# A transposed low-rank part whose shift comes as a column, and 34 identity products ahead of the first keys

## The chip, the cores and the metric

The kernel runs on all eight cores of one Trainium2 chip, with one launch and no exchange between the cores. The time is that of the slowest core, in device microseconds (us). Each core has a TensorE for products (PE in the profile), whose clock is granted at one of two levels, 1.2 or 2.4 GHz; a VectorE (DVE), a ScalarE (ACT) and a GpSimd (POOL); and SyncE (SP), which issues nearly all transfers here in one order.

## What is computed

One layer over 2048 tokens of width 1024, cut to what the change touches (the attention branch, the gates, the merge and the last normalisation are left out):

```
shift, scale, gate = split(silu(c) @ ada_w + ada_b, 3)
h = rms_norm(x, g_norm) * (1 + scale) + shift
kb, za = h @ w_in[:, keys], h @ w_in[:, low_rank]      # 256 and 16 columns
log_alpha = log_sigmoid(za @ w_alpha + b_alpha) / 16
state: S_c = diag(prod alpha) S_{c-1} + sum_s (k_s * prod_{j>s} alpha_j) v_s^T   # chunks of 64 tokens
ob_t = q_t^T S_chunk(t)
```

## The kernel before

**Tiling.** The sequence is cut into 16 blocks of 128 tokens, taken backwards in pairs. Each core owns two blocks of output and gets the state at its beginning by a scan over the 14 blocks ahead of them. For each block s, TensorE makes the 256 keys and the 16 low-rank columns (272 columns together, `KZ`) from the block's columns of x and the key weights. The factor 1 + scale is put into the weights (`wkz_f`, written by ScalarE slice by slice as the tiles of `ada_scale` arrive), the RMS factor `rs` is applied to a block's result, and the shift's part is one row `kz_row`, the same for all tokens, which is added to it.

**The start.** `spread_c` (line 611) spreads silu(c) over all partitions with eight fp32 products against the identity. Blocks 0 to 3 are made in plain fp32 by `first_keys` (line 603, each product is two records in the trace), and `column_sums` (line 620) takes their sums of squares with products of one moving column against ones. TensorE's order is: slices 0 to 3 of block 0, the sums of block 0, slices 4 and 5 of block 0, slices 0 to 5 of block 1, the sums of block 1, slices 6 and 7 of both, then blocks 2 and 3 each with their sums. `key_shift` (line 627) makes the shift's row in two halves of four slices, with the products of block 4 (`keys`, lines 573 to 575, three passes of split numbers) between them. Its slices wait for `shift`, which VectorE works out from the tiles of `ada_shift` (line 1005, `shift_of`) as they arrive.

**From the key row to the scan.** ScalarE copies the row out (line 1617, `kzrow_ready`). VectorE reads blocks 0 and 1 with it (`keys_read`, line 1116). TensorE transposes their 16 low-rank columns (`za_transpose`, line 640). ScalarE and VectorE split the result into a high and a low part (lines 1572, 1574 and 1120), and `decay_logits` (line 649) multiplies it with `w_alpha`. ScalarE and VectorE take the logarithms (lines 1581 to 1583 and 1129) and split them (lines 1590 and 1134). In `scan_step(0)` TensorE makes block 5, then `decay_sums` (line 673), the transposes of the next pair, and after ScalarE's exponential and VectorE's weighting of the keys the first `outer` product (line 690). Later steps have the same order, with two blocks of keys in each.

**RMS factors.** `seed_first` on ScalarE and `rms_first` on VectorE work out `rs` for the first four blocks together, when all four sums are there.

**Banks.** The column sums and the decay sums are in bank 4 (`c_acc`); the shift's row, the transposed low-rank part and the logits are in bank 7 (`z`); blocks 0 to 3 are in banks 0 to 3, later blocks in banks 5 and 6 by turns. **Queues.** Each engine works through its own instructions in the order written out by hand; SyncE's order of transfers is written out as well.

Of the kernel before, what the change touches and what calls it, by code (L numbers as in the profile page):

```python
# [14 lines left out]
P = 128  # L15
D = 1024
# [42 lines left out]
TABLES = dict(mod_b=24, norm_g=8, head_g=1, c=KB, ident=P, later=P, upto=P, suffix=P, chunks=2, dist=2 * WIN, valid=BLOCKS)  # L59
TABLES_FIRST = 24 + 8 + 1 + KB + P  # L60
# [19 lines left out]
def build(nc, ada_t, x_rows, x_cols, x_own, wkz_in, w_in, w_alpha, sinks, final_g,  # L80
# [167 lines left out]
    for name, n in TABLES.items():  # L248
# [15 lines left out]
    eps_col = cell(1)  # L264
    assert used[0] <= 280, used
# [5 lines left out]
    ps_p = (ps_x, ps_o)  # L271

    sem = nc.alloc_semaphore
    names = """first_loaded consts_loaded wkz_loaded xo_loaded final_loaded res_loaded stored
        tanh_c c_two_ready c_full_row c_ready c_kept_ready c_late_ready cols_squared cols_summed scale_summed shift_summed gate_summed gscale_ready shift_ready wkz_hi_ready wkz_f_ready wkz_ready kzrow_full kzrow_ready
# [13 lines left out]
     tanh_c, c_two_ready, c_full_row, c_ready, c_kept_ready, c_late_ready, cols_squared, cols_summed, scale_summed, shift_summed, gate_summed, gscale_ready, shift_ready, wkz_hi_ready, wkz_f_ready, wkz_ready, kzrow_full, kzrow_ready,  # L289
# [26 lines left out]
    def logits(p):  # L316

        return z
# [94 lines left out]
    with block:  # L413
# [154 lines left out]
        def _(pe):  # L568
# [46 lines left out]

            def column_sums(s):

                pe.wait_ge(cols_squared, s + 1)
                for k in range(KB):
                    last = mm(c_acc[:, s:s + 1], xr_raw[:, 4 + s % 2, k * P:(k + 1) * P], ones[:, 0:1], start=k == 0, stop=k == KB - 1)  # L620
                last.then_inc(cols_summed, 1)

            def key_shift(ks):

                for k in ks:
                    pe.wait_ge(shift_ready, k + 1)
                    last = mm(z[:, :KZ], shift[:, k:k + 1].to_broadcast([P, P]), wkz_raw[:, k, :], start=k == 0, stop=k == KB - 1)  # L627
                    if k == KB - 1:
                        last.then_inc(kzrow_full, 1)

            def za_transpose(p):
                pe.wait_ge(kz_ready, 2 * p + 2)
                if p == 0:
                    pe.wait_ge(kzrow_ready, 1)
                else:
                    pe.wait_ge(la_ready, p)
                if p == 4:
                    pe.wait_ge(rsrow_ready, 1)
                for i in range(2):
                    last = nc.tensor.transpose(logits(p)[0:RANK, i * P:(i + 1) * P], kz_of(2 * p + i)[:, 256:KZ], ident)  # L640
                last.then_inc(zaT_full, 1)
# [10 lines left out]
            def decay_sums(p):  # L652
# [5 lines left out]
                if p:  # L658
                    pe.wait_ge(c_read, p)
                else:  # L660
                    pe.wait_ge(rs_ready, 1)
# [31 lines left out]
            def rms_rows():  # L693

                pe.wait_ge(rs_ready, RMS_ORDER.index(OWN) + 2)
# [224 lines left out]
            spread_c()  # L920
            first_keys(0, range(0, 4))
# [8 lines left out]
            column_sums(2)  # L930
            first_keys(3)
# [6 lines left out]
            za_transpose(0)  # L938
# [37 lines left out]
        def _(dve):  # L976
# [55 lines left out]
            def rms(p, order, sums_of, n=2):  # L1032

                these = slice(2 * p, 2 * p + n)
                y, m, t = rs[:, these], rs_m[:, :n], rs_t[:, :n]
                dve.wait_ge(seed_ready, order)
                link(V.tensor_scalar(m, sums_of[:, these], 1.0 / D, EPS, ALU.mult, ALU.add))
# [33 lines left out]
            def rms_first():  # L1071

                dve.wait_ge(cols_summed, FIRST)
                rms(0, 1, c_acc, FIRST)
                dve.wait_ge(rs_ready, 1)

            def rms_pair(p):
                order = RMS_ORDER.index(p)
                dve.wait_ge(xr_squared, 2 * order + 2)
                rms(p, order + 2, ssq_x)  # L1080
                dve.wait_ge(rs_ready, order + 2)
# [14 lines left out]
            shift_of(0)  # L1096
            shift_of(1)
# [14 lines left out]
            rms_first()  # L1112

            def keys_read(s):
                dve.wait_ge(acc_full, s + 1)
                V.scalar_tensor_tensor(kz_of(s), key_bank(s)[:, :KZ], rs[:, s:s + 1], kz_row[:], ALU.mult, ALU.add).then_inc(kz_ready, 1)

            def low_rank(p):
                dve.wait_ge(zaT_hi_ready, 2 * p + 1)
                V.tensor_tensor(zaT[LOW_RANK_AT[1]:LOW_RANK_AT[1] + RANK, p % 2, :], logits(p)[0:RANK, 0:2 * P],  # L1120
# [357 lines left out]
        def _(act):  # L1478
# [45 lines left out]
            def rms_seed(p, sums_of, n=2):  # L1524

                these = slice(2 * p, 2 * p + n)
                link(A(root[:, these], sums_of[:, these], ACT.Ln, scale=1.0 / D, bias=eps_col))
                A(rs[:, these], root[:, these], ACT.Exp, scale=-0.5).then_inc(seed_ready, 1)

            def seed_first():  # L1530
                act.wait_ge(cols_summed, FIRST)
                rms_seed(0, c_acc, FIRST)

            def seed_pair(p):
                act.wait_ge(xr_squared, 2 * RMS_ORDER.index(p) + 2)
                rms_seed(p, ssq_x)
# [32 lines left out]
            def low_rank_high(p):  # L1569

                act.wait_ge(zaT_full, p + 1)
                A(zaT[0:RANK, p % 2, :], logits(p)[0:RANK, 0:2 * P], ACT.Copy).then_inc(zaT_hi_ready, 1)
# [49 lines left out]
            square(5)  # L1622
            weights(0)
            low_rank_high(1)
            seed_pair(2)
# [204 lines left out]
def shape_constants(core):  # L1830
# [15 lines left out]
    return ident, later, upto, suffix, chunks, dist, valid  # L1846
# [44 lines left out]
```

## Time and profile before

| what | us |
|---|---|
| three runs: median (lowest to highest) | 346.95 (346.09 to 347.53) |
| the profiled execution | 349.54 |
| its span, on the slowest core (core 5) | 347.7 |
| spans of the cores | 340.6 to 347.7 |
| TensorE busy on core 5 | 313.0 (90% of the span) |
| VectorE, ScalarE, GpSimd busy | 214.8, 169.3, 28.1 |
| moved by transfers | 62.48 MB |

Times in the rows are counted from the first instruction of the core they belong to; where none is named, this is core 5. TensorE is busy nearly throughout, but the start, up to some 64 us, has idle stretches and stretches at the lower clock. A wait of an engine is put down to what released it.

### The profile page before, as it was taken

Reading aid. Unit: us, or ns where it says so; the run is one execution under the profiler, and the core shown is the slowest. Engines: PE = TensorE matmul, PEld = TensorE weight load, DVE = VectorE, ACT = ScalarE, POOL = GpSimd, SP = SyncE. Lnnn points to the kernel's source line nnn. Section 1 sums busy time; section 2 is a strip of 40 time slices with the busy share of each in tenths; the row PEclk is TensorE's granted clock in tenths of the full one; section 3 lists DMA queues with packets and bytes.
Section 4 is the critical chain, followed back from the end, with each engine's and each line's share of the span. In section 5 each row is a group of like instructions: output and inputs, shape, how many; then the busy total and the mean of one; then the engine's idle time right before and its main releaser. Section 6 shows DMA issues by size and latency. Waiting matters only on the chain.

```text
span 347.7 us, 5151 instructions; the slowest of 8 cores (340.6 to 347.7 us)
## 1 busy us (share of the span) xinstructions
PE 313.0 (90%) x1990; PEld 262.8 (76%) x1990; DVE 214.8 (62%) x452; ACT 169.3 (49%) x314; POOL 28.1 (8%) x29
## 2 busy tenths in 40 slices
PE   4099996899999999999999897799999996999991
PEld 4088895485857668577998685778999996999791
DVE  2558465465667677925675777849775514655845
ACT  3243315574784663727535655235535534434412
POOL 0000000000000000000001111000000000577121
PEclk9999998999999999999999999999999998999998
DMA  8998999546467950002855631288384289175103
GB/s 197 328 321 307 322 286 321 173 164 223 140 186 244 277 170 2 0 1 62 218 172 214 164 142 62 65 299 247 117 243 150 119 239 328 74 243 171 70 2 121
DMA packets 17276, 62.48 MB, mean 180 GB/s; under 512 B 1970, under 2 KB 2148, under 8 KB 16996
## 3 DMA queue, kind: packets, MB, share of 16 engines
q1 hardware_dynamic: 16692, 60.58, 54.6%
q10 hardware_dynamic: 560, 1.57, 1.6%
q8 instruction: 16, 0.26, 0.4%
q14 instruction: 8, 0.07, 0.1%
HBM read 61.10 MB, written 1.05 MB: 179 GB/s over the span
## 4 chain that ended last, share of the span: by engine, by line
PE 69%; DVE 13%; ACT 7%; DMA 4%; issue 3%; POOL 2%; SPq 0%; DVEq 0%; ACTq 0%; POOLq 0%
PE bank L573 14%; PE bank L575 13%; PE bank L574 13%; PE bank L690 13%; PE bank L603 6%; DMA xt_first<-in_x_cols 4%; DVE w_lo L1171 3%; PE bank L620 2%; ACT w_hi L1545 2%; POOL m_lo L552 1%; PE bank L673 1%; PE bank L627 1%; ACT probs L1702 1%; DVE probs L1277 1%; POOL tmp L550 1%
## 5 line engine op out<-in xcount | busy, mean ns | idle before, releaser
L1171 DVE TENSOR_TENSOR w_lo<-w_raw,w_hi 128x1024 fp32r<-128x1024 f32 x52 | 62.2, 1221 | 33.7 <-ACT w_hi L1545 33.6
L1545 ACT ACTIVATE w_hi<-w_raw 128x1024 fp32r<-128x1024 f32 x52 | 53.1, 1050 | 10.9 <-DMA w_raw<-in_w_panels 10.9
L573 PE MATMUL bank<-h_hi,w_hi 128*128 128x256 f32 (+1 forms) x192 | 56.8, 296 | 0.1
L574 PE MATMUL bank<-h_lo,w_hi 128*128 128x256 f32 (+1 forms) x192 | 54.7, 285 | 0.0
L575 PE MATMUL bank<-h_hi,w_lo 128*128 128x256 f32 (+1 forms) x192 | 54.7, 285 | 0.0
L573 PEld LDWEIGHTS bank<-h_hi,w_hi 128*128 128x128 f32 x192 | 36.6, 191 | 1.5 <-issue 1.0
L574 PEld LDWEIGHTS bank<-h_lo,w_hi 128*128 128x128 f32 x192 | 36.7, 191 | 0.5 <-issue 0.5
L575 PEld LDWEIGHTS bank<-h_hi,w_lo 128*128 128x128 f32 x192 | 36.7, 191 | 0.0
L690 PE MATMUL bank<-xr_raw,kd 128*128 128x512 f32 x64 | 28.8, 593 | 1.4 <-issue 1.4
L603 PE MATMUL bank<-wkz_f,xt_first 128*128 128x272 f32 x48 | 16.3, 509 | 10.3 <-DMA xt_first<-in_x_cols 10.3
L573 PE MATMUL bank<-wkz_hi,xt_hi 128*128 128x272 f32 x72 | 23.7, 329 | 0.7 <-DVE xt_lo L1046 0.7
L541 POOL TENSOR_TENSOR gt_lo<-gt_plain,gt_hi 128x512 fp32r<-128x512 f32 x4 | 5.1, 1279 | 211.6 <-ACT gt_hi L1696 211.6
L603 PEld LDWEIGHTS bank<-wkz_f,xt_first 128*128 128x128 f32 x48 | 11.8, 253 | 13.5 <-issue 10.5
L690 PEld LDWEIGHTS bank<-xr_raw,kd 128*128 128x128 f32 x64 | 11.6, 190 | 13.2 <-issue 13.2
L575 PE MATMUL bank<-wkz_hi,xt_lo 128*128 128x272 f32 x72 | 21.5, 299 | 0.0
L574 PE MATMUL bank<-wkz_lo,xt_hi 128*128 128x272 f32 x72 | 21.4, 298 | 0.0
L573 PE MATMUL bank<-y_hi,w_hi 128*128 128x256 f32 x64 | 18.9, 295 | 2.7 <-issue 2.7
L573 PE MATMUL bank<-w_hi,h_hi 128*128 128x512 f32 x48 | 19.3, 403 | 0.0
L574 PE MATMUL bank<-y_lo,w_hi 128*128 128x256 f32 x64 | 18.8, 293 | 0.0
L575 PE MATMUL bank<-w_hi,h_lo 128*128 128x512 f32 x48 | 18.8, 391 | 0.0
L575 PE MATMUL bank<-y_hi,w_lo 128*128 128x256 f32 x64 | 18.7, 292 | 0.0
L574 PE MATMUL bank<-w_lo,h_hi 128*128 128x512 f32 x48 | 18.7, 389 | 0.0
(256 smaller groups left out, 694.0 us busy)
## 6 DMA issues: line engine op xcount, KB each, us to landing
w_raw<-in_w_panels SPq DMA_DIRECT2D x52, 512.0 KB, 6.5
xr_raw<-in_x_rows SPq DMA_DIRECT2D x12, 512.0 KB, 7.2
xt_raw<-in_x_cols SPq DMA_DIRECT2D x9, 512.0 KB, 9.0
ada_shift<-in_ada_t SPq DMA_DIRECT2D x3, 1024.0 KB, 21.3
ada_scale<-in_ada_t SPq DMA_DIRECT2D x2, 1024.0 KB, 14.3
gate_a_tile<-in_ada_t SPq DMA_DIRECT2D x4, 512.0 KB, 5.1
gate_b_tile<-in_ada_t SPq DMA_DIRECT2D x4, 512.0 KB, 5.5
xt_first<-in_x_cols SPq DMA_DIRECT2D x3, 512.0 KB, 18.6
```

The lines of the kernel that those rows point to most:

```text
L541: T(gt_lo[:, 2 * t:2 * t + 2], gt_plain[:, 2 * t:2 * t + 2], gt_hi[:, 2 * t:2 * t + 2].bitcast(F32), ALU.subtract).then_inc(gt_ready, 1)
L550: T(tmp[:, b, :NT], tmp[:, b, :NT], tmp2[:, b * NT:(b + 1) * NT], ALU.add).then_inc(m_plain, 1)
L552: T(m_lo[:, n, :], tmp[:, b, :NT], m_hi[:, n, :].bitcast(F32), ALU.subtract).then_inc(m_ready, 1)
L573: mm(o, a_hi, b_hi, start=start, stop=False)
L574: mm(o, a_hi, b_lo, start=False, stop=False)
L575: return mm(o, a_lo, b_hi, start=False, stop=stop)
L603: last = mm(key_bank(s)[:, :KZ], first_cols(s)[:, k * P:(k + 1) * P], wkz_f[:, k, :], start=k == 0, stop=k == KB - 1)
L620: last = mm(c_acc[:, s:s + 1], xr_raw[:, 4 + s % 2, k * P:(k + 1) * P], ones[:, 0:1], start=k == 0, stop=k == KB - 1)
L627: last = mm(z[:, :KZ], shift[:, k:k + 1].to_broadcast([P, P]), wkz_raw[:, k, :], start=k == 0, stop=k == KB - 1)
L690: last = mm(o, kd_of(p)[:, i, a], rows_of(s)[:, b], start=s == 0, stop=s == PREFIX - 1)
L1171: V.tensor_tensor(w_lo[:, r], w_raw[:, r], w_hi[:, r].bitcast(F32), ALU.subtract).then_inc(w_ready, 1)
L1545: A(w_hi[:, q % RING], w_raw[:, q % RING], ACT.Copy).then_inc(w_hi_ready, 1)
```

## The change

**The low-rank part of blocks 0 and 1** doesn't wait for the shift's row any more. VectorE scales the 16 columns of the two blocks by `rs` alone (`low_rank_scaled`), between the first and the second tile of the shift. TensorE transposes them between the sums of block 2 and block 3, into bank 6 (`za_first`). The shift's part of these columns is made apart: in each half of `key_shift`, four products with one moving column (`za_shift`) come ahead of the four of the row, with the 16 columns of the weights as the stationary operand. ScalarE copies this column out and adds it as the bias when it makes the high part; VectorE adds it when it makes the low part. `keys_read` of blocks 0 and 1 then reads only 256 columns.

**34 identity products** (`keep_busy`), the identity times itself into a part of bank 4 that nobody reads, stand between `spread_c` and the first keys.

**What moves with it.** The RMS factors of the first four blocks are made in two pairs, the first as soon as blocks 0 and 1 have their sums, and the sums of the second pair are in bank 2. The shift's row goes from bank 7 to bank 4. The low parts of block 5 (`cols_low(5)`) stand ahead of the first low-rank part on VectorE, and the square of row block 5 stands behind the next pair's low-rank part on ScalarE. The table `valid` is in the first of the two transfers of the tables. Where `rs_ready` is counted, it counts one more.

```diff
+            def keep_busy(n):
+
+                for _ in range(n):
+                    mm(c_acc[:, P:2 * P], ident, ident, start=True, stop=True)
+
             def key_shift(ks):
 
                 for k in ks:
                     pe.wait_ge(shift_ready, k + 1)
-                    last = mm(z[:, :KZ], shift[:, k:k + 1].to_broadcast([P, P]), wkz_raw[:, k, :], start=k == 0, stop=k == KB - 1)
+                    last = mm(za_shift, wkz_raw[:, k, 256:KZ], shift[:, k:k + 1], start=k == 0, stop=k == KB - 1)
+                    if k == KB - 1:
+                        last.then_inc(zacol_full, 1)
+                pe.wait_ge(rs_ready, 1)
+                for k in ks:
+                    last = mm(c_acc[:, :KZ], shift[:, k:k + 1].to_broadcast([P, P]), wkz_raw[:, k, :], start=k == 0, stop=k == KB - 1)
                     if k == KB - 1:
                         last.then_inc(kzrow_full, 1)
 
             def za_transpose(p):
-                pe.wait_ge(kz_ready, 2 * p + 2)
                 if p == 0:
-                    pe.wait_ge(kzrow_ready, 1)
+                    pe.wait_ge(za_scaled, 2)
                 else:
+                    pe.wait_ge(kz_ready, 2 * p + 2)
                     pe.wait_ge(la_ready, p)
...
             pe.wait_ge(first_loaded, 16)
             spread_c()
+            keep_busy(34)
             first_keys(0, range(0, 4))
...
             column_sums(2)
+            za_transpose(0)
             first_keys(3)
             column_sums(3)
             key_shift((0, 1, 2, 3))
...
             key_shift((4, 5, 6, 7))
             pe.wait_ge(consts_loaded, 16 * CONSTS)
             pe.wait_ge(masks_ready, 1)
-            za_transpose(0)
             decay_logits(0)
...
+            def low_rank_scaled():
+                for s in range(2):
+                    dve.wait_ge(acc_full, s + 1)
+                    V.tensor_scalar(kz_of(s)[:, 256:KZ], key_bank(s)[:, 256:KZ], rs[:, s:s + 1], None, ALU.mult).then_inc(za_scaled, 1)
...
             shift_of(0)
+            rms_first(0)
+            low_rank_scaled()
             shift_of(1)
...
             shift_of(4)
-            rms_first()
+            cols_low(5)
...
+            low_rank(0)
+            rms_first(1)
             dve.wait_ge(kzrow_ready, 1)
             keys_read(0)
             keys_read(1)
-            low_rank(0)
-            cols_low(5)
             keys_read(2)
...
+                if p == 0:
+                    act.wait_ge(zacol_full, 1)
+                    A(za_col[0:RANK, :], za_shift, ACT.Copy).then_inc(zacol_ready, 1)
+                    act.wait_ge(zacol_ready, 1)
+                    A(zaT[0:RANK, 0, :], za_first, ACT.Identity, bias=za_col[0:RANK, :]).then_inc(zaT_hi_ready, 1)
...
             cols_square(2)
+            seed_first(0)
             cols_square(3)
             low_rank_weights()
             cols_high(4)
-            seed_first()
+            seed_first(1)
             cols_high(5)
+            low_rank_high(0)
             act.wait_ge(kzrow_full, 1)
-            A(kz_row[:], z[:, :KZ], ACT.Copy).then_inc(kzrow_ready, 1)
-            low_rank_high(0)
+            A(kz_row[:], c_acc[:, :KZ], ACT.Copy).then_inc(kzrow_ready, 1)
             log_terms(0)
             log_decay_high(0)
             square(4)
-            square(5)
             weights(0)
             low_rank_high(1)
+            square(5)
```

## Rows read from the trace of the kernel before

**Rows 1.** Cores: span and mean granted clock of each.

```profile
core 0: 340.6 us, clock 0.983
core 5: 347.7 us, clock 0.985
```

**Rows 2.** Timeline (start, length, engine, line): first outer product on cores 0 and 5.

```profile
59.92 3.67 PE L690 MATMUL bank<-xr_raw,kd 128*128 128x512 f32 x8 [1.43 <-issue]
64.09 3.67 PE L690 MATMUL bank<-xr_raw,kd 128*128 128x512 f32 x8 [1.43 <-issue]
```

**Rows 3.** Busy time by stage (length, engines, PEclk, DMA share, GB/s); longest TensorE wait.

```profile
65.00:70.00 5.00, 5.00 (x15) 2.34 (x14) 2.57 (x8) 2.14 (x4) 0.00 (x0) 1.00 0.30 94
64.00:160.00 96.00, 95.27 (x466) 66.10 (x467) 61.09 (x134) 57.62 (x103) 0.00 (x0) 1.00 0.42 135
...
PE bank L573 <- issue: 2.7, 1, 2.7
```

**Rows 4.** Chain that ended last, in order of time: start, length, what.

```profile
17.88 3.97 PE bank L603 x8
21.85 3.20 PE bank L620 x16
25.05 6.42 PE bank L603 x16
31.47 1.68 PE bank L620 x16
33.15 5.61 PE bank L603 x24
...
45.89 1.94 PE bank L627 x8
...
50.85 1.85 PE bank L627 x8
```

**Rows 5.** Timeline of TensorE, the first products and the wait behind them.

```profile
3.87 3.75 PE L611 MATMUL bank<-tables,small 128*128 128x128 f32 x16 [3.87 <-DVE small L1090]
17.88 3.97 PE L603 MATMUL bank<-wkz_f,xt_first 128*128 128x272 f32 x8 [10.26 <-DMA xt_first<-in_x_cols]
```

**Rows 6.** Timeline of ScalarE and VectorE: key weights, fifth slice on; last shift tiles.

```profile
23.42 0.93 ACT L1552 ACTIVATE wkz_f<-wkz_raw,small 128x272 f32<-128x272 f32 x2 [3.56 <-DVE small L1016]
...
43.25 1.23 DVE L1005 SCALAR_TENSOR_TENSOR ada_shift<-ada_shift,c_silu 128x1024 f32<-128x1024 f32 x1 [2.44 <-DMA ada_shift<-in_ada_t]
...
48.41 0.16 DVE L1030 TENSOR_TENSOR small<-small,tables 128x1 f32<-128x1 f32 x1
```

**Rows 7.** Busy time by stage on core 3, then on core 0.

```profile
20.75:23.75 3.00, 2.07 (x19) 1.98 (x18) 2.04 (x7) 0.80 (x2) 0.00 (x0) 1.00 0.98 288
24.00:27.25 3.25, 3.25 (x9) 2.44 (x8) 3.11 (x9) 1.68 (x3) 0.00 (x0) 0.50 1.00 339
...
21.00:24.00 3.00, 2.85 (x19) 2.66 (x18) 2.63 (x7) 1.18 (x3) 0.00 (x0) 1.00 0.95 280
24.00:27.00 3.00, 3.00 (x15) 2.47 (x14) 2.61 (x9) 1.65 (x3) 0.00 (x0) 1.00 1.00 355
```

**Rows 8.** Stages and timeline behind the key row.

```profile
53.00:57.50 4.50, 1.41 (x8) 0.98 (x9) 3.17 (x6) 2.09 (x5) 0.00 (x0) 1.00 1.02 322
57.50:61.00 3.50, 3.50 (x18) 3.50 (x17) 1.59 (x3) 2.62 (x6) 0.00 (x0) 0.51 0.98 314
...
54.39 0.38 PE L640 MATMUL bank<-tables,kz 128*16 128x128 f32 x2 [1.71 <-DVE kz L1116]
55.77 0.47 PE L649 MATMUL bank<-w_al,zaT 81*128 81x256 f32 x2 [1.00 <-DVE zaT L1120]
59.63 0.69 DVE L1134 TENSOR_TENSOR la_lo<-la,la_hi 128x512 fp32r<-128x512 f32 x1 [0.69 <-ACT la_hi L1590]
61.58 0.39 PE L673 MATMUL bank<-la_hi,later_r 128*128 128x512 f32 x1
```

**Rows 9.** Timeline of TensorE: sixteen small records.

```profile
222.14 0.69 PE L825 MATMUL bank<-v_win,probsT 128*64 128x64 f32 x16 [1.77 <-DVE ya L1298]
```

More of the change, by code:

```diff
@@ L56 @@
 ADA_TILES = ((0, 1), (2, 3), (4, 5), (6,), (7,))
-TABLES = dict(mod_b=24, norm_g=8, head_g=1, c=KB, ident=P, later=P, upto=P, suffix=P, chunks=2, dist=2 * WIN, valid=BLOCKS)
-TABLES_FIRST = 24 + 8 + 1 + KB + P
+TABLES = dict(mod_b=24, norm_g=8, head_g=1, c=KB, valid=BLOCKS, ident=P, later=P, upto=P, suffix=P, chunks=2, dist=2 * WIN)
+TABLES_FIRST = 24 + 8 + 1 + KB + BLOCKS + P
 PIECES = ((0, 0, 512), (1, 0, 512), (0, 512, 512), (1, 512, 256), (1, 768, 256))
@@ L264, in build @@
     eps_col = cell(1)
+    za_col = cell(1)
     assert used[0] <= 280, used
@@ L619, in column_sums @@
                 for k in range(KB):
-                    last = mm(c_acc[:, s:s + 1], xr_raw[:, 4 + s % 2, k * P:(k + 1) * P], ones[:, 0:1], start=k == 0, stop=k == KB - 1)
+                    last = mm(col_sums[s // 2][:, s % 2:s % 2 + 1], xr_raw[:, 4 + s % 2, k * P:(k + 1) * P], ones[:, 0:1], start=k == 0, stop=k == KB - 1)
                 last.then_inc(cols_summed, 1)
@@ L638, in za_transpose @@
                     pe.wait_ge(rsrow_ready, 1)
+                to = logits(p)[0:RANK, 0:2 * P] if p else za_first
                 for i in range(2):
-                    last = nc.tensor.transpose(logits(p)[0:RANK, i * P:(i + 1) * P], kz_of(2 * p + i)[:, 256:KZ], ident)
+                    last = nc.tensor.transpose(to[:, i * P:(i + 1) * P], kz_of(2 * p + i)[:, 256:KZ], ident)
                 last.then_inc(zaT_full, 1)
@@ L1030, in shift_of, with rms @@
                 V.tensor_tensor(shift[:, k:k + n], shift[:, k:k + n], mod_col[:, k:k + n], ALU.add).then_inc(shift_ready, n)
-            def rms(p, order, sums_of, n=2):
-                these = slice(2 * p, 2 * p + n)
-                y, m, t = rs[:, these], rs_m[:, :n], rs_t[:, :n]
+            def rms(p, order, sums):
+                these = slice(2 * p, 2 * p + 2)
+                y, m, t = rs[:, these], rs_m[:, :2], rs_t[:, :2]
                 dve.wait_ge(seed_ready, order)
-                link(V.tensor_scalar(m, sums_of[:, these], 1.0 / D, EPS, ALU.mult, ALU.add))
+                link(V.tensor_scalar(m, sums, 1.0 / D, EPS, ALU.mult, ALU.add))
                 link(V.tensor_tensor(t, y, y, ALU.mult))
@@ L1522, in square, with rms_seed, seed_first @@
                 A(squares, rows_of(s), ACT.Square, accum_out=ssq_x[:, s:s + 1]).then_inc(xr_squared, 1)
-            def rms_seed(p, sums_of, n=2):
-                these = slice(2 * p, 2 * p + n)
-                link(A(root[:, these], sums_of[:, these], ACT.Ln, scale=1.0 / D, bias=eps_col))
+            def rms_seed(p, sums):
+                these = slice(2 * p, 2 * p + 2)
+                link(A(root[:, these], sums, ACT.Ln, scale=1.0 / D, bias=eps_col))
                 A(rs[:, these], root[:, these], ACT.Exp, scale=-0.5).then_inc(seed_ready, 1)
-            def seed_first():
-                act.wait_ge(cols_summed, FIRST)
-                rms_seed(0, c_acc, FIRST)
+            def seed_first(p):
+                act.wait_ge(cols_summed, 2 * p + 2)
+                rms_seed(p, col_sums[p])
             def seed_pair(p):
                 act.wait_ge(xr_squared, 2 * RMS_ORDER.index(p) + 2)
-                rms_seed(p, ssq_x)
+                rms_seed(p, ssq_x[:, 2 * p:2 * p + 2])
             def w_high(q):
@@ L1845, in shape_constants @@
     valid = (token >= 0).astype(np.float32)
-    return ident, later, upto, suffix, chunks, dist, valid
+    return valid, ident, later, upto, suffix, chunks, dist
 def kernel(x, c, ada_w, ada_b, norm_g, w_in, w_alpha, b_alpha, sinks, head_norm_g,
```

32 lines of the change are left out of this document (20 added, 12 removed).

## Prediction

> **What bounds the kernel now.** I read the cores first, since the time is that of the slowest. In the profiled execution core 5 ends at 347.7 us and core 0 at 340.6 [rows 1]. Next I looked for the point from which all cores run alike: the first outer product, line 690. It starts at 59.92 on core 0 and at 64.09 on core 5 [rows 2], so 4.2 of the 7.1 us between cores 0 and 5 are there before the scan has begun. From there to 160 us TensorE is busy 95.27 of 96.00 us [rows 3]; in the waits of core 5 behind 64 us the longest is 2.7 us ahead of line 573 late in the kernel [rows 3]. So whatever moves that first outer product earlier on the slowest core moves the end by as much, and the rest of the reading is of the first 64 us of core 5.
>
> There the chain of waits shows two kinds of loss. **The clock at the start.** Eight records of line 603 take 3.97 us at 17.88, sixteen column-sum records 3.20 us, the next sixteen of line 603 6.42 us; but later 24 records of line 603 take 5.61 us (0.234 us each) and sixteen column sums 1.68 us [rows 4]. The first ones run at twice the spacing, so at 1.2 GHz, though the granted clock is printed as 1.00 from the start: no change of level is recorded before them. What ran before was eight products of line 611, 3.75 us, and then an idle stretch of 10.26 us in which TensorE waited for the first block [rows 4, 5]. **The chain behind the key row.** The shift's row is complete at 50.85 + 1.85 = 52.70 [rows 4], and line 690 starts at 64.09: 11.39 us, nearly all of it a serial chain over four engines, with a fall of the granted clock in it: 0.51 from 57.5 to 61.0, after a stretch of 4.5 us in which TensorE was busy 1.41 us [rows 8].
>
> **Part 1, the 34 identity products.** They start at 3.87 + 3.75 = 7.6 us. At the spacing of line 611 (3.75 / 8 = 0.47 us each) all 34 would take 15.9 us, to 23.5; at half of it 8.0 us, to 15.6. The low stretch of dense products from 25.05 lasted to about 30.4 (16 records at 0.234 and twice that make 6.42 us with some 11 slow ones), 5.4 us. If it is as long here, from line 611's first product on, it ends at 9.3: 3.6 products are done at 0.47 by then, and 30.4 at 0.235 end at 16.4, ahead of 17.88, when the first block's products can start. They cost nothing, then: the wait for the transfer hides them; without that cover each would cost its 0.235. What they save is that the start runs at full clock: 8 records at 0.234 take 1.87 instead of 3.97, the sums 1.68 instead of 3.20, the next 16 records 3.74 instead of 6.42. Not all of it counts. The third item needs the fifth slice of the key weights, which ScalarE writes from 23.42, some 23.9 [rows 6]; the first two would be done at 21.4. So TensorE waits 2.5 us, and the start of the third item moves only from 25.05 to 23.9: saved 1.15 + (6.42 - 3.74) = 3.8 us.
>
> Against that stands a second fall. From 19.8 to 23.9 there would be only column sums and idling. Core 3 already shows such a pattern (4 and 7 do as well), since its clock rose within the first block: TensorE was busy 2.07 of 3.00 us, all but little of it column sums, and then the clock read 0.50 from 24.0 to 27.25 with TensorE busy throughout [rows 7]. Core 0 had the like, a shorter one, and stayed at 1.00 [rows 7]. As the light stretch would now be longer than on core 3, I take a fall of 3.4 us on the slowest core, which loses 1.7; bounds 0 (core 0) and 2.7 (low as long as the 5.4 us from 25.05). **Part 1: 3.8 - 1.7 = 2.1 us**, between 1.1 and 3.8.
>
> **Part 2, what is added ahead of the key row.** The two transposes of line 640 (0.38 us [rows 8]) now stand between two key blocks that run back to back: -0.35. Their inputs are ready: VectorE's refinement of six short operations and two scalings of 16 columns stand between shift tiles, and the seeds they need follow the square of the third block. They delay the second shift tile by some 1.6 us, which TensorE wants only behind the fourth block, at 45.89 now [rows 4]. Then come the eight products that make the shift's column: 16 records with one moving column. The nearest row above is the column sums, 1.68 us for 16; below, line 825, sixteen small records in 0.69 us [rows 4, 9]. I take 1.2, nearer the column sums, since both have one moving column. **Part 2: -1.55 us**, between -1.0 and -2.0. The Trainium skill (TensorE: Matmul & The Clock Gate, LDWEIGHTS) says that a weight load takes time by its columns, here 16 instead of the 128 of the column sums; by that alone these would be nearer 0.7 and the sum 0.5 better; no row here has a 16-column load by itself.
>
> A floor: the last shift tile arrives by VectorE at 48.41 + 0.16, its first tile having landed at 43.25 [rows 6]. Nothing of the change moves these transfers, so the key row can't be complete before 48.6 + 1.9 = 50.5. By parts 1 and 2 it is complete at 52.70 - 2.1 + 1.55 = 52.15, above that floor.
>
> **Part 3, the chain behind it.** Call the row's completion K. The transposed part now only wants the column, complete 1.85 before K; from the transposes' end to the logits both engines now need 55.77 - 54.39 - 0.38 = 1.0 us [rows 8], and ScalarE's copy of the column comes on top, so some 0.5 us is to spare. VectorE has one block's low parts (1.2 us) ahead of it, moved from behind the first key reads, but it is done by 49.8. So the decay logits start at K rather than at 55.77 = K + 3.07 [rows 8]. From logits to the last low part of the decays the trace has 59.63 + 0.69 - 55.77 = 4.55 us [rows 8]; the row's copy, 0.4, is now ahead of the logarithms on ScalarE but fits into the logits' 0.47. The refinement of blocks 2 and 3 and four key reads are done on VectorE while ScalarE takes the logarithms. The sixth block's 24 products fill K + 0.4 to K + 3.4 (about 3 us at full clock, by what the fifth takes between the two halves of the key row, 45.89 + 1.94 to 50.85 [rows 4]), so they no longer bound: the decay sums start at K + 4.6. From there to line 690 the trace has 64.09 - 61.58 = 2.51 [rows 2, 8]. That is K + 7.15 in place of K + 11.39: **4.25 us**. The fifth row block's square, which moves behind, is queued on ScalarE ahead of nothing that is late: one square (1.04 us) still fits between the high part and the weights, and the second goes behind the next transposed part.
>
> The new stretch has idle TensorE of 1.2 us, 0.9 us of small work, and 1.5 us of idling, 3.75 in all with 2.8 of them idle. The earlier fall came after 4.5 us with 3.1 idle [rows 8]; the wait of 1.43 ahead of line 690 alone was followed by no fall. I take this as near enough to fall, 3.4 us at half speed, now within the outer products: **-1.7 us**, between 0 and -3.4 (two such stretches).
>
> **Sum.** 2.1 - 1.55 + 4.25 - 1.7 = 3.1 us earlier at line 690, and everything behind it as before. Transfers are no obstacle: row and column blocks needed after line 690 come from a queue whose DMA share is 0.30 from 65 to 70 us, so it has slack there [rows 3]. The profiled execution took 349.54 us, 1.84 more than its span; it holds the late wait of 2.7 us [rows 3], by about which it lies above the median of 346.95. That wait isn't touched. On the median: 346.95 - 3.1 = **343.8 us** (346.4 for an execution like the profiled one).
>
> **Rivals.** (a) The clock holds: neither the light stretch at 20 us nor that ahead of line 690 brings a fall. For it speaks core 0 [rows 7]; against it, core 3 and the fall at 57.5 [rows 7, 8]. Then 3.8 - 1.55 + 4.25 = 6.5, cut by the floor of 50.5 to at most 2.2 + 4.25 = 6.4: 340.6 us. (b) The falls are long: the low level lasts 5.4 us at the start and 6.8 behind. Then 1.1 - 1.55 + 4.25 - 3.4 = 0.4: 346.5 us; the start is given back and the shorter chain too. For it speaks that the time is that of the worst of eight cores, whose levels change at different moments. (c) Slower: the identity products don't raise the clock, run 0.47 us apart to 23.5, and the first block waits 5.7 us behind them. It decides from the point where they end after 17.9; if the clock then still has to rise as it does now, 346.95 + 5.7 + 1.55 - 4.25 = 350.0. Against it: dense products did raise it within 5.4 us elsewhere [rows 4]. (d) The low-rank part isn't on the path: the key reads and not the logits set the decays. Then only parts 1 and 2 count, 0.55 us, 346.4; against it speaks that the logits follow VectorE's and ScalarE's work on the transposed part directly, after waits of 1.71 and 1.00 us [rows 8].
>
> **How the numbers follow.** Forecast 0.50, (a) 0.22, (b) 0.15, (c) 0.06, (d) 0.07. 0.5% is 1.7 us, about what a measurement of this kernel can tell from no change: below 345.2 is faster, above 348.7 slower. The forecast's own spread is 342 to 345.5; with (a) whole and most of (b) and (d), the range is 340.8 to 346.5. Faster 0.73: the forecast and (a) nearly whole, a little of (b); slower 0.06, (c); the rest the same.
>
> **What would show it.** On the slowest core: identity products ending before the first block's; line 603's first records near 0.23 us; a granted clock of 0.50 somewhere from 22 to 29; the key row complete near 52; logits directly behind it; line 690 near 61 with perhaps a low stretch in it, and the rest of the trace shifted unchanged. I am wrong if the identity products end after 18, if ScalarE's transposed part or VectorE's queue holds the logits, if the column's products cost more than 2 us, or if later waits for weight panels grow by what was gained.

## The result and the profile after

The changed kernel took **359.31 us** (median of five runs, 357.88 to 359.82): a ratio of 1.035 to the kernel before, 95% interval 1.0302 to 1.0399. That is 12.4 us slower, where 3.1 us faster was forecast; it lies outside the range, and no rival had it. The kernel before took 346.09 to 347.53 us in four runs beside it and 359.13 in a fifth. The experiments below add a second number: when it was timed again among them, on one chip throughout, the same kernel took 346.22 us, 0.9973 times the kernel before (0.9959 to 0.9987). Which chip the first number is from isn't on record. A run now and then has cores at a mean clock of some 0.8 to 0.9 with any of these kernels, and the ratios (not the medians) leave such runs out where there are others, but in the recorded set all five runs of the changed kernel were of that sort, with one or two pairs of neighbouring cores each time. Both numbers have to be explained.

**Where the 12 us are.** The cores of the profiled execution (358.73 us), the answer to [rows 1]:

```profile
core 0: 342.6 us, clock 0.984
core 1: 340.3 us, clock 0.985
core 2: 356.9 us, clock 0.894
core 3: 356.3 us, clock 0.893
core 4: 344.3 us, clock 0.974
core 5: 344.7 us, clock 0.977
```

Only cores 2 and 3 are late; the other six end between 340.3 and 344.7, where the kernel before had 340.6 to 347.7 [rows 1]. Busy time by stage, TensorE alone (length, PE busy and records, granted clock, DMA share, GB/s), core 0 and then core 2:

```profile
64.00:163.00 99.00, 98.37 (x508) 1.00 0.38 132
164.00:200.00 36.00, 34.96 (x255) 1.00 0.58 204
200.00:300.00 100.00, 94.23 (x776) 1.00 0.54 174
300.00:326.00 26.00, 25.79 (x163) 1.00 0.47 162
...
64.00:163.00 99.00, 98.37 (x503) 1.00 0.45 131
164.00:200.00 36.00, 36.00 (x233) 0.81 0.62 179
200.00:300.00 100.00, 98.19 (x715) 0.80 0.54 161
300.00:326.00 26.00, 25.89 (x195) 0.81 0.55 161
328.00:340.00 12.00, 11.54 (x52) 1.00 0.42 115
```

Up to 163 us the two cores are alike. Then core 2 reads a granted clock of 0.81, neither of the two levels, for some 163 us of its work on its own blocks, and returns to 1.00 at 326 us. One of the large groups of TensorE in 164 to 326 us shows the price (busy, mean ns), core 0 and then core 2; the other large ones take 7 to 12% longer as well:

```profile
L577 PE MATMUL bank<-h_lo,w_hi 128*128 128x256 f32 (+1 forms) x159 | 45.4, 285 | 0.0
...
L577 PE MATMUL bank<-h_lo,w_hi 128*128 128x256 f32 (+1 forms) x160 | 49.2, 307 | 0.0
```

**The front.** The edits themselves are all ahead of 65 us. The timeline of core 5 there answers [rows 4], [rows 5], [rows 8] and [rows 2]:

```profile
17.12 2.07 PE L606 MATMUL bank<-wkz_f,xt_first 128*128 128x272 f32 x8 [1.50 <-ACT wkz_f L1579]
19.02 1.84 PE L628 MATMUL bank<-ones,xr_raw 128*128 128x1 f32 x16
23.67 6.23 PE L606 MATMUL bank<-wkz_f,xt_first 128*128 128x272 f32 x16 [2.80 <-ACT wkz_f L1579]
...
38.72 0.38 PE L654 MATMUL bank<-tables,kz 128*16 128x128 f32 x2
...
44.38 0.35 PE L635 MATMUL bank<-small,wkz_raw 128*16 128x1 f32 x8
44.66 3.26 PE L640 MATMUL bank<-wkz_raw,small 128*128 128x272 f32 x8
...
51.63 2.10 PE L640 MATMUL bank<-wkz_raw,small 128*128 128x272 f32 x8
53.37 0.60 PE L663 MATMUL bank<-w_al,zaT 81*128 81x256 f32 x2
...
58.15 0.50 PE L687 MATMUL bank<-la_hi,later_r 128*128 128x512 f32 x1 [1.15 <-DVE la_lo L1161]
...
60.76 3.67 PE L704 MATMUL bank<-xr_raw,kd 128*128 128x512 f32 x8 [1.43 <-issue]
```

The first keys take 2.07 instead of 3.97 us, the logits follow the key row directly, and line 704 (690 before) starts 3.3 us earlier than on core 5 before [rows 2]. But behind the first column sums TensorE idles 2.80 us, and the next 16 records take 6.23; the first half of the key row takes 3.26, the second 2.10. These are two falls of the clock, as the stages of core 5 show:

```profile
20.00:23.50 3.50, 0.87 (x8) 0.72 1.01 331
23.50:27.00 3.50, 3.33 (x8) 0.50 0.97 305
...
45.00:48.00 3.00, 3.00 (x10) 0.57 0.99 330
```

On cores 2, 6 and 7 the second of them comes later, in the first outer products (core 2):

```profile
58.25 6.68 PE L704 MATMUL bank<-xr_raw,kd 128*128 128x512 f32 x8 [1.43 <-issue]
```

### The profile page after: what moved, and what is told of

The parts are those of the page before. It is cut to its first block, busy times and chain, and to the rows that moved or that the text cites. A ratio compares the mean times of both kernels' runs of the same rounds, so it can differ in the third digit from the quotient of the medians.

```text
span 356.9 us, 5332 instructions; the slowest of 8 cores (340.3 to 356.9 us)
## 1 busy us (share of the span) xinstructions
PE 336.5 (94%) x2074; PEld 285.2 (80%) x2074; DVE 218.3 (61%) x460; ACT 170.3 (48%) x317; POOL 24.5 (7%) x29
## 4 chain that ended last, share of the span: by engine, by line
PE 81%; DVE 6%; DMA 6%; ACT 3%; issue 1%; SPq 1%; POOL 0%; DVEq 0%; ACTq 0%; POOLq 0%
PE bank L576 17%; PE bank L578 17%; PE bank L577 17%; PE bank L704 13%; DMA ada_scale<-in_ada_t 5%; PE bank L606 4%; DVE w_lo L1198 2%; PE bank L628 1%; PE bank L812 1%; DMA w_raw<-in_w_panels 1%; PE bank L687 1%; PE bank L640 1%; ACT w_hi L1572 1%; PE bank L783 1%; DVE ada_scale L1020 1%
## 5 line engine op out<-in xcount | busy, mean ns | idle before, releaser
L576 PE MATMUL bank<-h_hi,w_hi 128*128 128x256 f32 (+1 forms) x192 | 60.3, 314 | 0.0
L577 PE MATMUL bank<-h_lo,w_hi 128*128 128x256 f32 (+1 forms) x192 | 58.2, 303 | 0.0
L578 PE MATMUL bank<-h_hi,w_lo 128*128 128x256 f32 (+1 forms) x192 | 58.2, 303 | 0.0
L576 PEld LDWEIGHTS bank<-h_hi,w_hi 128*128 128x128 f32 x192 | 41.3, 215 | 1.2 <-issue 1.1
L577 PEld LDWEIGHTS bank<-h_lo,w_hi 128*128 128x128 f32 x192 | 41.4, 215 | 0.5 <-issue 0.5
L578 PEld LDWEIGHTS bank<-h_hi,w_lo 128*128 128x128 f32 x192 | 41.4, 215 | 0.0
L704 PE MATMUL bank<-xr_raw,kd 128*128 128x512 f32 x64 | 31.9, 644 | 1.4 <-issue 1.4
L577 PE MATMUL bank<-w_lo,h_hi 128*128 128x512 f32 x48 | 20.8, 434 | 0.0
L1020 DVE SCALAR_TENSOR_TENSOR ada_scale<-ada_scale,c_silu 128x1024 f32<-128x1024 f32 x8 | 9.6, 1222 | 11.9 <-DMA ada_scale<-in_ada_t 7.3
L606 PE MATMUL bank<-wkz_f,xt_first 128*128 128x272 f32 x48 | 13.3, 436 | 3.4 <-ACT wkz_f L1579 2.5
```

Of the source, the lines that this page charges most:

```text
L576: mm(o, a_hi, b_hi, start=start, stop=False)
L577: mm(o, a_hi, b_lo, start=False, stop=False)
L578: return mm(o, a_lo, b_hi, start=False, stop=stop)
L606: last = mm(key_bank(s)[:, :KZ], first_cols(s)[:, k * P:(k + 1) * P], wkz_f[:, k, :], start=k == 0, stop=k == KB - 1)
L704: last = mm(o, kd_of(p)[:, i, a], rows_of(s)[:, b], start=s == 0, stop=s == PREFIX - 1)
L1020: V.scalar_tensor_tensor(tile, tile, 0.5, c_two_row[:], ALU.mult, ALU.mult, accum_out=mod[:, at:at + 1]).then_inc(done, 1)
```

## The experiments

**A. Which edit brings the 0.81 clock?** Three theories: the change brings neighbouring cores into step, which had started line 690 2.0 to 4.2 us apart before; the identity products bring it by themselves; the low-rank part does. Four kernels, each timed in 12 runs beside 35 of the kernel before.

The change without its products:

```diff
             spread_c()
-            keep_busy(34)
             first_keys(0, range(0, 4))
```

> The changed kernel without the 34 identity products; all else as changed. What is to be explained: the changed kernel's slowest two cores run at a granted clock of 0.81 from 164 to 327 us, in the wide products, and end at 357; its other six cores end at 340 to 345. Theory N (neighbours in step): cores 0 and 1, 2 and 3, 4 and 5, 6 and 7 are pairs, and a pair is held at 0.81 when its two cores reach the wide products within less than some 2 us of each other; the products took away what held them apart, since before, one core of each pair had its clock raised earlier than the other and its first outer product 2.0 to 4.2 us earlier. Then without the products the clock rises at different moments again, the pairs are 2 us or more apart, no 0.81, and the slowest core is 1 us better than before by the shorter chain: 344 to 347 us. Theory P (the products themselves, their current at the start, bring the 0.81 later): none here either, 344 to 347. Theory L (the low-rank part made apart, or simply the scan beginning earlier, brings it): 0.81 on at least one pair here too, 357 or more.

Measured: 346.57 us, ratio 0.9996 (0.9980 to 1.0013). The low-rank part alone gives no gain, and the 0.81 clock showed in one run of 12 (380.15, a whole die).

The kernel before with the 34 products (and `keep_busy`) and nothing else:

```diff
             spread_c()
+            keep_busy(34)
             first_keys(0, range(0, 4))
```

> The kernel before with the 34 identity products alone. Theory N: the clock is up for the first block on all cores, the two cores of a pair keep only the difference of their transfers (under 1 us), so at least one pair runs at 0.81 in the wide products: 357 to 363 us. Theory P: the same. Theory L: no 0.81, and the start is better by 1 to 2 us: 344.5 to 346.

Measured: 347.5 us, 1.0015 (0.9995 to 1.0034). One run of 12 took 359.24 us, with cores 2 and 3 at a mean clock of 0.895, as in the recorded set; the theory of the products wanted 357 us or more as the usual time, so it falls. By themselves the products are worth nothing.

The change, with odd cores shifted by 12 further products:

```diff
+            odd = pe.to_reg(pe.partition_id() % 2)
             pe.wait_ge(first_loaded, 16)
             spread_c()
             keep_busy(34)
+            with pe.If_eq(odd, 1):
+                keep_busy(12)
+            pe.end_ifs()
```

> The changed kernel with 12 more identity products on the odd cores alone (46 against 34), chosen by the core's number with a branch on TensorE; they take 12 x 0.23 = 2.8 us. Theory N: the odd core of each pair comes to the wide products 1 to 3 us behind the even one, more than half of the pairs' difference before; the 0.81 is gone or rare, and the slowest core ends near the unchanged cores' 345 or up to 2.8 later: 345 to 349 us. Theory P: the products are there, so 0.81 on at least one pair as in the changed kernel: 357 to 362 us.

Measured: 345.58 us, 0.9953 (0.9934 to 0.9973).

The change with more products on every core:

```diff
-            keep_busy(34)
+            keep_busy(46)
```

> The changed kernel with 46 identity products on all cores; what the odd cores do in the run before it, but on every core. Theory N: no difference within a pair beyond that of the transfers, so 0.81 on at least one pair and 357 to 362 us. Theory P: the same, or more of it. It tells whether a later beginning alone, without a difference between neighbours, is enough to be rid of the 0.81; then 345 to 349 us.

Measured: 346.47 us, 0.9988 (0.9968 to 1.0007). All three theories wanted 357 us or more from at least one of these kernels. As no median gave that, the changed kernel itself had to run on this chip, with the shifted one once more.

> The changed kernel itself, with nothing edited, on the chip of the first four experiments. What is to be told apart: whether the 0.81 clock of neighbouring cores in the wide own-block products belongs to this exact kernel, or to the chip and the hour of the recorded runs. Theory K (this kernel, with its 34 products and its low-rank part, brings it): 357 to 360 us in most runs, as in the five recorded ones, although its neighbours with no products and with 46 products stayed at 346.5. Theory C (it belongs to the conditions of the recorded runs): 345.5 to 347 us, a ratio of 0.996 to 1.001 to the kernel before, with 0.81 in about 1 run of 12 as in its neighbours. Taken together with the run of no products (346.57) it then gives the worth of the 34 products alone.

Measured: 346.22 us (345.04 to 346.87, 11 runs), 0.9973 (0.9959 to 0.9987); no core at 0.81. So the 0.81 clock doesn't come with this kernel whenever it runs.

> The kernel with 12 further products on odd cores alone, a second time, beside the changed kernel itself. If the first measurement (345.58, ratio 0.995) was the odd cores' shift against their neighbours, the ratio to the changed kernel is again 0.995 or lower and odd cores again end 3 to 5 us ahead of even ones; if it was only the hour, it comes out as the changed kernel within 0.3%. In case the changed kernel is at 357 or more here, the theory of neighbours in step gives this one under 348.

Measured: 345.7 us, 0.9960 (0.9936 to 0.9983), 0.15% under the changed kernel; in its profile odd cores end at 338.2, 342.8, 344.5 and 341.2 us, even ones at 342.4, 338.2, 338.8 and 342.0. By the time it can't be told from the changed kernel, so the 0.995 is not shown to be the shift's. The cores do show something: over all its runs odd cores end at 340.2 us in the mean and even ones at 341.6 (339.4 and 341.7 the first time), where the changed kernel has 342.3 and 342.5.

> The changed kernel itself once more, nothing edited, some time after its second measurement. It asks how often the 0.81 clock of neighbouring cores comes: 5 of 5 in the recorded runs, none of 11 in the second measurement. If it comes with the conditions of a set of runs and not with this kernel: none or one of the runs, a median of 345.5 to 347 and a ratio of 0.996 to 1.001, as in the second measurement. If it comes by chance with the kernel, a third of the runs or more should show it, at 357 to 360.

Measured: 346.49 us, 0.9967 (0.9925 to 1.0010). One of these six runs took 383.91 us, with cores 4 to 7 at mean clocks of 0.796 to 0.817; the median of the other five is 345.73. In all, one run of 17 of this kernel had such cores here, a whole die and not a pair, and five of five in the recorded set. The pair of the recorded set came to other kernels here: two neighbouring cores at mean clocks of 0.88 to 0.91, and 355 to 360 us, in two of 90 runs of the kernel before (358.76 and 360.36), one of 12 with the 34 products alone, and further below one of 12 of the kernel before with 34 and 12 products (358.49) and two of eight of the last kernel (355.23 and 356.17). So the state needs none of the edits.

**B. Where did the front's 3.1 us go?** On this chip the change gains 0.3%, not 0.9%. The theory: both falls of the clock are made by the change's own idle stretches, and give its gain back. Three groups of identity products go into TensorE's idle stretches, 12, 5 and 6 (`fill_idle` is `keep_busy` with a bank as its argument; line 704 starts 7.0 us behind the key row with them as without, so they hold nothing up):

```diff
             column_sums(0)
+            fill_idle(12, c_acc)
...
                 first()
+                if p == 0:
+                    pe.wait_ge(kzrow_ready, 1)
+                    fill_idle(5, c_acc)
                 decay_sums(p)
...
                 second()
+                if p == 0:
+                    pe.wait_ge(kz_ready, FIRST)
+                    fill_idle(6, g_acc[0])
                 outer(2 * p)
```

> The changed kernel with three more groups of identity products in TensorE's idle stretches of the start: 12 behind the first column sums (idle 2.5 to 3.1 us on the scaled key weights there), 5 ahead of the first decay sums (idle 1.15), 6 ahead of the first outer products (idle 1.43). Theory F (the front gain of the change is given back by falls of the clock behind its own idle stretches: 16 first-key products in 5.5 to 6.2 us instead of about 4, and 8 key-row or 8 outer products in up to 6.7 instead of 3.7): the key products behind the first fill take about 4 us, the outer ones 3.67 on every core, and the time falls by 1.5 to 3 us under the changed kernel's, to about 343.5 to 345. Theory E (what the start gains is lost again at a later fall or wait, whatever the start does): the time stays within 1 us of the changed kernel's.

Measured: **343.08 us** (342.89 to 344.39), 0.9898 (0.9880 to 0.9916). This beats both kernels. Stages of core 2, as above, from 17 us on:

```profile
17.00:20.00 3.00, 3.00 (x22) 1.00 1.00 298
20.00:23.00 3.00, 3.00 (x29) 1.00 1.04 315
23.00:26.00 3.00, 3.00 (x16) 1.00 0.94 313
26.00:29.00 3.00, 3.00 (x23) 1.00 0.99 354
```

Then only the 12 behind the first column sums, with the low-rank part and without it:

```diff
             column_sums(0)
+            fill_idle(12, c_acc)
             first_keys(0, range(4, 6))
```

> The changed kernel with one of the three added groups alone: 12 identity products behind the first column sums, none ahead of the decay sums and the outer products. It splits the 3.1 us (346.22 to 343.08) that the three groups gave together. If the first fall of the clock (16 first-key products in 5.5 to 6.9 us instead of about 4) carries most of it: 343.3 to 344.5, and cores still take 6.6 us for the first outer products now and then. If the later falls carry it: 345 to 346.

Measured: 343.49 us, 0.9896 (0.9874 to 0.9918). The first fall carries nearly all of it. In the profile no core has a fall at the first outer products any more, but five have one at the key row. The kernel with the shifted odd cores bears the gap out in another way: in its first profile the odd cores begin the first keys at 20.3 to 21.1 us, have no idle stretch behind the sums, and take 3.9 us for the 16 records, where the even ones idle 1.9 to 3.3 us and take 3.9 to 6.5.

> The kernel before with 34 products ahead of the first keys and 12 behind the first column sums; no low-rank part. If the products' half of the change was worth its 2 us, and only lost them again in the idle stretch that it made for itself: 344.5 to 345.5 (about 2 us under the 346.8 of the kernel before), while 34 products without the 12 gave 347.5. If the falls of the clock behind the key row (57 to 61 us) return whatever the start gains: 346.5 to 347.5.

Measured: 345.48 us, 0.9952 (0.9921 to 0.9984), that is 2.0 us under the 34 products alone (2.2 by the ratios). Timelines of core 2, with 34 products and then with the 12 more:

```profile
24.21 6.73 PE L603 MATMUL bank<-wkz_f,xt_first 128*128 128x272 f32 x16 [3.29 <-ACT wkz_f L1558]
```

```profile
20.64 2.92 PE L624 MATMUL bank<-tables 128*128 128x128 f32 x24
24.18 3.90 PE L603 MATMUL bank<-wkz_f,xt_first 128*128 128x272 f32 x16 [0.62 <-ACT wkz_f L1564]
```

The 16 records begin at the same moment, since ScalarE's slice sets it, and end 2.9 us earlier. Last, the old chain with its own idle stretches filled as well:

```diff
+            pe.wait_ge(seed_ready, 1)
+            pe.wait_ge(rs_ready, 1)
+            fill_idle(7, c_acc)
             za_transpose(0)
+            fill_idle(4, c_acc)
             decay_logits(0)
+            fill_idle(3, c_acc)
...
+                    pe.wait_ge(kz_ready, FIRST)
+                    fill_idle(6, g_acc[0])
                 outer(2 * p)
```

> The same with the idle stretches of the old chain filled too: 7 products ahead of the transposes (idle 1.7), 4 ahead of the logits (idle 1.0), 3 behind them (idle 0.7), 6 ahead of the first outer products (idle 1.43). No low-rank part: set beside the changed kernel with all its fills (343.08) it tells what the shorter chain is worth once the clock no longer falls on either side. Theory S (the shorter chain is worth its 4.2 us between the key row and the first outer products, less the 0.4 us of transposes and 0.7 of columns put on the path): 345.5 to 347, that is 2.5 to 4 over the filled changed kernel. Theory M (the chain is hidden in the main by keys(5), which can fill the wait): within 1.5 us of it, 343.5 to 344.5.

Measured: 345.45 us, 0.9951 (0.9928 to 0.9973). The filled changed kernel is 2.4 us faster by the medians and 1.8 by the ratios (0.0053 of 347): between the two theories, the shorter chain is worth about half of the 4.2 us that it saves on the path. The profiles show why. With both filled, the stretch from the key row to the first outer product is 7.0 us instead of 10.5, so 3.5 shorter and not 4.2 (the old chain had a fall in it), and the stretch from the first slices to the key row is 22.9 instead of 21.2, 1.7 longer, by the products put on the path and the falls there.

One fall was left in the front of the filled kernel, at the key row. Three products of full width were put between the narrow ones:

```diff
             column_sums(3)
+            fill_idle(3, c_acc)
             key_shift((0, 1, 2, 3))
```

> The changed kernel with all three groups of fills, and 3 identity products more between the last column sums and the column of the low-rank part. The one fall that is left in the start of the filled kernel stands there, on three cores (clock 0.50 from about 42.5 to 46 us, key row 3.1 to 3.6 instead of 2.1), straight behind 16 products of one column each and the 8 narrow ones of the new column. Theory W (the stretch of narrow products brings it): no core falls between 40 and 50 us, the key row takes 2.1 on all, and the time is within 0.7 us of 343.1, since the 0.64 us of products now stand on every core's path. Theory T (it follows from something else, a transfer or a phase): two to four cores fall there as before, and the time is 0.3 to 0.9 us longer.

Measured: 344.14 us, 0.9897 (0.9854 to 0.9939); the median of the six runs without cores at 0.9 is 343.6. One core of eight still falls (key row 3.79 us, the others 2.10), three did before. That is fewer, as the theory of the narrow products has it, but not none: this one stays open.

The two by two, each beside the kernel before of its own set of runs:

| | no more products | 34 | 34 and 12 |
|---|---|---|---|
| without the low-rank part | 1 | 1.0015 | 0.9952 |
| with it | 0.9996 | 0.9973 | 0.9896 |

And where the cores stood (worked out from the timelines: means over the eight cores of one profiled execution, in us; "slices" is the end of the 16 records behind the first sums; the last column is the mean of the cores' ends over all runs that the ratio counts, where the others are of one):

| kernel | slices | key row done | line 704 starts | and its first eight end | core's end | over the runs |
|---|---|---|---|---|---|---|
| before | 30.3 | 51.5 | 62.8 | 66.5 | 343.8 | 342.9 to 343.3 (four sets) |
| 34 products | 29.8 | 51.0 | 62.4 | 66.1 | 343.4 | 343.4 |
| 34 and 12 | 27.6 | 49.0 | 60.9 | 64.6 | 341.7 | 341.6 |
| 34 and 12, old chain filled | 27.9 | 49.2 | 59.7 | 63.4 | 341.2 | 340.9 |
| no products | 28.6 | 51.8 | 58.9 | 63.7 | 341.6 | 342.3 |
| changed, second time | 29.5 | 52.7 | 59.8 | 63.8 | 341.8 | 342.4 |
| changed, 12 behind the sums | 28.1 | 51.5 | 58.6 | 62.3 | 339.9 | 339.0 |
| changed, all fills | 27.5 | 50.4 | 57.4 | 61.1 | 339.2 | 339.4 |

A position from one execution is good to 1 or 2 us: without products the slices end 1.7 us earlier than before, though no edit touches TensorE's work ahead of them. The clock rose at other moments there: the first sums take 1.84 us on five cores, where in the profile of before they take 3.41 on four.

## Why the prediction was wrong

**The recorded 12 us.** The step that failed is the last of the sum, "everything behind it as before", and with it the sign that the rest of the trace would be shifted unchanged. In its place two neighbouring cores of the profiled execution had a clock of 0.81 from 163 to some 327 us and ended 12 us behind the other six. No term or rival had a third level of the clock. Whether an edit caused it: the same kernel had it in none of 11 runs and in one of 6 in the experiments, and its relatives with fewer or more products, with and without the low-rank part, had medians of 343.1 to 347.5 us. The kernel before and kernels without the low-rank part had pairs of such cores too, now and then. So it isn't a price that the kernel always pays, and it isn't the edits' alone. What made it come five times of five in the recorded set, with the kernel before at 346.95 beside it, stays open; no kernel here could call it up in most of its runs. That the kernel before had one run of five at 359.13 in that set, against two of 90 with a pair later, speaks for the conditions of the set, but isn't proof.

**The forecast of 3.1 us**, held against the runs without it:

- *The 34 products* end at 15.6 us on core 5 and cost nothing, as said, and the first eight records take 2.07 us (1.87 forecast). Right, but for a core of eight in some profiles (core 5 with the 34 products alone, core 4 of the changed kernel's second profile): there TensorE idled 2.1 to 2.5 us behind the products, the clock was down again at 18 us, and the records took 3.7.
- *The second fall* came where it was put, but on every core, and was undersized. I took 1.7 us, by core 3 [rows 7], with 2.7 as the bound; in the pair of timelines above it costs 6.73 - 3.90 = 2.8. With the 34 products alone four cores lose the 1.7 (records of 5.59) and four 2.5 to 3.0. In the kernel before only cores 3, 4 and 7 fall there. With this term at 2.8 part 1 is 1.0 instead of 2.1 on the slowest core, as measured: its slices are done at 31.9 us before and at 30.9 with the 34 products. The median didn't follow even that.
- *Part 2*: 0.38 for the transposes and 2 x 0.35 for the column, 1.1 us instead of 1.55. On a core without a fall there (core 1 of the recorded profile) the stretch from the slices to the key row is 22.2 us instead of 21.2. Eight records of the column take 0.35 us with 16 columns of stationary operand, beside 1.84 for 16 records of the column sums with 128. The Trainium skill (TensorE: Matmul & The Clock Gate, LDWEIGHTS) says that a load takes time by its columns; by that they were to be nearer 0.7 than my 1.2, and the trace agrees.
- *Not in the sum*: a fall at the key row. No core of the kernel before or of the three variants without the low-rank part falls between 40 and 50 us; with it four do in the recorded profile and five in the second. It costs 3.26 - 2.10 = 1.2 us in the row on core 5 and some more in the products behind it. In the mean of the second profile the stretch from the slices to the key row is 23.2 us, so some 1.0 over the 22.2 without a fall. The row is complete at 52.7. The floor of 50.5 wasn't one: with 34 and 12 products and the old chain the row is complete at 49.0 in the mean, and on core 5 the last shift tile is through VectorE at 45.8 there instead of 48.6.
- *Part 3*: from the row to line 704 11.35 us became 7.04 in the mean, 4.3 us; forecast 4.25. Right. The fall behind it was put at 1.7 on the slowest core. It came on three cores in the recorded profile and one in the second, at 6.7 - 3.7 = 3.0; the others have had theirs at the key row, but for core 1 of the recorded profile and cores 3 and 6 of the second, which had neither. The term was right in kind and in its bounds; it stood in one of two places.
- *The sum at line 704*: in the mean of the profiles the first eight outer products end 2.7 us earlier, on the slowest core 65.8 instead of 68.2, 2.4 us. So of 3.1 most was there, in these two executions.
- *Behind it*: the mean of the cores' ends moves by 2.1 us between the same two executions, but over all runs only by 0.9 (343.3 to 342.4, and 343.1 to 342.3 the third time), and the time by 0.9 and 1.1 (by the ratios). The profile of before was a late one and the changed kernel's an early one. What the usual execution gains is some 0.9 us, on the slowest core as in the mean. From the end of the first eight outer products to the core's end the profiles take 277.3 us before and 278.0 with the change, so "everything behind it as before" loses 0.7 here too; by this the usual gain at line 704 is some 1.6 and not 2.7, an estimate, since the kernel before has one profile. I had taken the gain from the median as if the slowest core of the profile were the usual one. It was picked by its late wait of 2.7 [rows 3], and I knew that it lay above the median. The same wait picks the last core in other kernels (the waits of TensorE from 275 to 300 us: core 2 without products, span 346.5 us; core 4 with all fills, 341.3):

```profile
PE bank L576 <- issue: 3.1, 1, 3.1
```

```profile
PE bank L576 <- issue: 2.9, 1, 2.9
```

On core 5 of the changed kernel's second profile, one of its two latest at 344.4 us, the chain shows what stands there:

```profile
286.44 6.42 DMA w_raw<-in_w_panels
```

A core that comes earlier to a panel that lands when it did before waits longer there. Whether the panels take back the 0.7 was not tried by moving them. That a gain in the mean need not be one of the time is shown by two kernels: with no products the cores end 0.6 us earlier in the mean of the runs and the time is that of the kernel before (0.9996), and with 12 more products on odd cores they end 2.4 us earlier and the time gains 1.4 (0.9960).

**The rivals.** With the recorded conditions aside, rival (b), both falls long, 0.4 us gained, 346.5, is nearest to what happened: 0.9 and 1.1 us gained by the ratios. Its long fall behind the row came on one to three cores only; the fall at the key row stood in its place on the others. I gave it 0.15. Its argument, that the time is that of the worst of eight cores whose levels change at different moments, was the right one, and the rows of cores 3, 4 and 7 were there to size it: a stretch that is light on three cores of eight becomes light on all when the work ahead of it gets faster. Rival (a), the clock holds, 340.6, needed the 12 products, and then came to 343.5, with falls still left at the key row.

## What to carry to other kernels

Products that lift the clock are worth only as much as the idle stretch behind the faster work is covered too: 34 products alone gave nothing, and 12 more in the gap that they opened gave 2.0 us. The shortened chain gave nothing without products, 1.5 us with the 34 and 1.9 with 34 and 12 (the table's ratios). Price a fall by the whole run of records behind it (3.9 us became 6.7), and write down for each core where its falls are, since removing one can move it rather than end it. When a result is far off while most cores of the profile end where they should, as six of eight did here, run the same kernel again, and the kernel before beside it, before an edit is blamed. Compare the cores' ends over all runs: two profiled executions alone made 2.1 us of what was 0.9.

## What the runs showed of the hardware

A granted clock of 0.81 on two neighbouring cores, entered and left together (163 and some 327 us), while the other two of the die read 1.00 in the same work; the products then took 307 instead of 285 ns. In other runs whole dies had it (385.73 us with the kernel before, cores 4 to 7 at mean clocks of 0.81 to 0.87), and pairs came with the kernel before as well (358.76 us, cores 0 and 1 at 0.88 and 0.89). The Trainium skill (TensorE: Matmul & The Clock Gate, Seeing it yourself) knows a third level of 13/16 that takes a whole die once three of its cores run dense products. The level agrees with 0.81. The rest doesn't agree with these runs: all cores run the wide products together in every profile, most runs have no such core, and in the recorded set it came to pairs.
